# Feed-forwards and the output products ahead of them as plain fp32 matmuls, straight from a landing ring

## The chip, the cores and the metric

The kernel is one program on one core of a Trainium2 chip. The metric is the device time of one execution in microseconds (us), median over several; lower is better. The engines are PE (TensorE), DVE (VectorE), ACT (ScalarE), POOL (GpSimd) and SP (SyncE, which here only issues DMAs). In the profile PEld is TensorE's loading of the stationary operand, recorded apart from the matmul itself.

## What is computed

Two blocks of a transformer, one after the other, on 512 tokens of width 1024. The first block (mixers and routed experts) is not touched. The second has two layers; each is attention, an output product with `w_out`, a residual add, a norm and a feed-forward with a short causal convolution:

```python
def conv_ffn(xn, w_up, conv_w, conv_b, w_down):
    T = xn.shape[1]
    u = xn @ w_up                                   # 512x1024 @ 1024x5632
    u_pad = jnp.pad(u, ((0, 0), (CONV_W - 1, 0), (0, 0)))
    c = sum((conv_w[j] * u_pad[:, j:j + T] for j in range(CONV_W)), conv_b)
    gate, val = jnp.split(c, 2, axis=-1)
    return (jax.nn.silu(gate) * val) @ w_down       # 512x2816 @ 2816x1024

for layer in range(DEPTH):                          # 2
    ...
    h = h + attention(...)                          # ends in  o @ w_out, 512x1024 @ 1024x1024
    h = h + conv_ffn(rms_norm_2(h, f_norm[layer]), f_w_up[layer], ..., f_w_down[layer])
```

Everything is float32.

## The kernel before

The program is a row of stages. A stage (`Stage`) opens its own tiles and semaphores, gives each engine a straight list of instructions, and ends in a barrier (L70); the order on an engine is the order in which the code is written, and nothing reorders it.

**Numbers in two parts.** For the large products the kernel doesn't multiply float32 by float32. It keeps each operand as two tiles of type fp32r (`F32R`): a copy in that type ("hi"; ACT writes it) and the rest ("lo"; DVE subtracts). A product of two operands is then three matmuls, hi by hi, hi by lo and lo by hi, into the same PSUM bank. Other places of the program, which do not change, use plain float32 matmuls, among them the sums by `pair_ones` (L3048, L3062) and the expert products (L2044).

**Attention** of either layer is `paired_attention`. For each of 32 groups (8 pairs of heads by 4 tiles of 128 tokens) DVE's `keep` writes the output twice, as hi (L1590) and lo (L1592). It also brings the first two 1 MB pieces of `w_out` into a landing tile (`Early`).

**The stage between** is `product_norm`. Pieces of `w_out` (4 of 512 rows by 512 columns, two landing slots) are split by ACT (L1106, L1108) and DVE (L1158, L1162). PE takes piece by piece, in each the four token tiles, in each four slices of 128 rows, in each the three matmuls (L1045): 192 matmuls of 128x128 by 128x512. DVE adds to `x` (`keep`, L1135), ACT squares (L1084), ACT and DVE make the root and its inverse, DVE writes the normed rows (L1145), PE turns them with eight transposes for each token tile (`turn_rows`, L1055), ACT writes the turned halves as hi (L1095), DVE as lo (L1151). PE turns tiles 0 and 1 ahead of its last product tile and tiles 2 and 3 behind it. SP also starts the first four chunks of the feed-forward's weights there, and ACT and DVE split two of them.

**The feed-forward** is `conv_ffn`. It has 66 chunks of weights of 128x1024 (512 KB): 44 of `w_up` (gate and value of 22 feature tiles in turn), then 22 of `w_down`. Four landing slots, three slots for split chunks. For each chunk ACT copies to hi (L3466) and DVE subtracts to lo (L3488), two chunks ahead of PE. An up chunk is 24 matmuls (L3437) into one of four banks; DVE convolves from there (L3504, L3505, L3507), ACT applies silu (L3475), DVE multiplies (L3512), and ACT and DVE split the product into `hidden_hi` (L3478) and `hidden_lo` (L3493). A down chunk is 24 matmuls too (L3450), six for each of the four token tiles in the order 2, 3, 0, 1; tiles 0 and 1 use the banks of the up chunks and wait for their convolutions. DVE adds the sums to `x` (L3531). PE waits for the semaphore `split` for each chunk; SP loads again on `split`, two chunks late. In the first layer DVE and ACT also compute angles for the next stage (`side`) in the down part.

Of the kernel before, what the change touches and what calls it, by code (L numbers as in the profile page):

```python
# [1002 lines left out]
def product_norm(nc, parts, w, x, early, bufs, gain, nT, ffn, side):  # L1003


    (oh, ol), (hh, hl) = parts, nT
    wh, wl, xn, row = bufs
    HK, NL, NC = KD // 2, 2, 4
    wv = w.rearrange("(g k p) n -> g p k n", p=P, k=HK)
    chunks = [(c0, g) for c0 in (0, 512) for g in range(2)]  # L1010
    with Stage(nc) as st:
        land, landed = early.land, early.landed
# [3 lines left out]
        hi_ready, split, used = st.sem("w_hi_ready"), st.sem("w_split"), st.sem("chunk_used")  # L1016
        ffn_hi = st.sem("ffn_w_hi_ready")
# [4 lines left out]
        rows_hi, rows_lo = st.sem("halves_hi_ready"), st.sem("halves_lo_ready")  # L1022
# [15 lines left out]
        def _(pe):  # L1038
            def product(c, t):
                g = c % 2  # L1040
                for k in range(HK):
                    if c == 0 and t == 0:
                        pe.wait_ge(split, k + 1)
                    for j, (h, v) in enumerate(((oh, wh), (oh, wl), (ol, wh))):
                        mm = nc.tensor.matmul(ps[c // 2][t][:, :], h[:, g * HK + k, t * P:(t + 1) * P], v[:, c % NL, k, :],  # L1045
                                              start=(g + k + j == 0), stop=(g == 1 and k == HK - 1 and j == 2))
                return mm

            def turn_rows(t):
                pe.wait_ge(normed, t + 1)  # L1050
                if t >= 2:
                    pe.wait_ge(rows_lo, 2 * t - 2)
# [6 lines left out]
            for c in range(NC):  # L1059
                if c:  # L1060
                    pe.wait_ge(split, HK + c)
                for t in range(LT):
                    if c == NC - 1 and t == LT - 1:
                        pe.wait_ge(kept, LT)
                        turn_rows(0)
                        turn_rows(1)
                    mm = product(c, t)
                    if c % 2:
                        mm.then_inc(summed, 1)
                    elif t == LT - 1:  # L1070
                        mm.then_inc(used, 1)
            for t in range(2, LT):
# [3 lines left out]
        def _(act):  # L1076
# [15 lines left out]
            def rows_hi_part(t):  # L1092
                for half in range(2):
                    act.wait_ge(turned, 2 * t + half + 1)
                    nc.scalar.activation(hh[:, half * HK:(half + 1) * HK, t * P:(t + 1) * P],  # L1095
                                         ps[0][2 * (t % 2) + half][:, :].rearrange("p (k n) -> p k n", k=HK), ACT.Copy) \
                        .then_inc(rows_hi, 1)

            for c in range(NC):
                act.wait_ge(landed[c % NL], 16 * (c // NL + 1))  # L1100
                if c == NL:
                    act.wait_ge(used, 1)
                elif c > NL:
                    act.wait_ge(summed, LT)
                for k in range(HK if c == 0 else 0):
                    nc.scalar.activation(wh[:, 0, k, :], land[:, 0, k, :], ACT.Copy).then_inc(hi_ready, 1)  # L1106
                if c:
# [3046 lines left out]
```

## Time and profile before

| | us |
|---|---|
| time, median of 3 | 4164.89 (4163.84 to 4169.29) |
| span of the profiled execution | 4167.8 |
| PE busy in it | 3632.9 (87%) |
| DVE, ACT busy | 1958.1 (47%), 1143.7 (27%) |
| layer 0: product, turn and norm behind it, up, down | 48.4, 8.3, 249.2, 123.5 |
| layer 1: the same | 48.1, 8.3, 242.1, 131.6 |

The profile is of one execution, whose span is 2.9 us over the median. The last two lines are stretches of time between the first matmul of each part and the first of the next. Matmuls are pipelined: one is recorded as lasting longer than the distance to the next, so what a stream of them costs is read from the distance between starts, or from the length of a stretch over the count in it.

### The profile page before, as it was taken

What the parts mean: (1) busy time and instruction counts of PE and PEld (TensorE: products, weight loads), DVE (VectorE), ACT (ScalarE), POOL (GpSimd) and SP (SyncE); (2) the same over time, 40 slices, a digit from 0 to 9 for tenths busy, and PEclk for the clock granted to TensorE, in tenths of its full rate; (3) what the DMA queues carried; (4) which work ended last, traced back from release to release, by engine and by line L of the source; (5) the groups of instructions that cost most, each with busy time, mean ns of one, the idle gap of its engine ahead of it and who ended that gap; (6) DMA issues with size and microseconds to landing.
All of it is one profiled execution on the core that took longest, in us unless ns stands there. A gap on an engine that the chain in (4) does not pass through costs nothing. (4 is left out here: it accounts for less than half of the span.)

```text
span 4167.8 us, 71056 instructions
## 1 busy us (share of the span) xinstructions
PE 3632.9 (87%) x29972; PEld 2565.1 (62%) x29972; DVE 1958.1 (47%) x3688; ACT 1143.7 (27%) x2375; POOL 648.3 (16%) x687
## 2 busy tenths in 40 slices
PE   5978878999979897989769777798899997899999
PEld 4845663444448783858553222396788776677877
DVE  4688751001045556756640000255477445656762
ACT  2124510000023413434310000225432223663221
POOL 0014400111102301525200000014100001430000
PEclk8998888999989998989889999999999998999999
DMA  4142248999941213010269999810123221012322
GB/s 171 58 162 63 77 185 315 394 395 394 394 146 80 89 49 115 4 43 4 95 233 401 402 401 400 309 56 21 63 91 96 91 93 43 22 47 66 96 91 81
DMA packets 195492, 660.04 MB, mean 158 GB/s; under 512 B 27708, under 2 KB 86076, under 8 KB 145368
## 3 DMA queue, kind: packets, MB, share of 16 engines
q1 hardware_dynamic: 182392, 621.16, 39.7%
q0 software_dynamic: 12784, 34.35, 3.2%
q8 instruction: 238, 3.90, 0.4%
q14 instruction: 78, 0.64, 0.0%
HBM read 626.01 MB, written 29.44 MB: 157 GB/s over the span
## 5 line engine op out<-in xcount | busy, mean ns | idle before, releaser
L3488 DVE TENSOR_TENSOR ffn_w_lo<-ffn_landing,ffn_w_hi 128x1024 fp32r<-128x1024 f32 x128 | 156.9, 1226 | 295.7 <-ACT ffn_w_hi L3466 295.7
L3437 PE MATMUL ffn_ps<-ffn_inT_hi,ffn_w_hi 128*128 128x512 f32 x704 | 279.2, 397 | 3.5 <-PEq L70 3.5
L3437 PE MATMUL ffn_ps<-ffn_inT_lo,ffn_w_hi 128*128 128x512 f32 x704 | 278.1, 395 | 0.0
L3437 PE MATMUL ffn_ps<-ffn_inT_hi,ffn_w_lo 128*128 128x512 f32 x704 | 277.4, 394 | 0.0
L2044 PE MATMUL up_ps<-w_quarter,rowsT 128*64 128x512 f32 x1024 | 235.9, 602 | 38.5 <-DMA w_quarter<-in_moe_w 38.4
L2044 PE MATMUL down_ps<-w_quarter,hiddenT 128*64 128x512 f32 x1024 | 236.4, 601 | 32.3 <-DMA w_quarter<-in_moe_w 30.3
L2044 PE MATMUL gate_ps<-w_quarter,rowsT 128*64 128x512 f32 x1024 | 236.6, 608 | 27.6 <-DMA w_quarter<-in_moe_w 18.8
L1960 POOL DMA_INDIRECT summed_dram<-gains_then_rows,part_row x48 | 74.7, 1557 | 932.1 <-DVE gains_then_rows L2174 927.2
L2104 ACT ACTIVATE rowsT<-misc_ps 128x384 f32<-128x384 f32 (+1 forms) x64 | 27.9, 438 | 603.9 <-PE misc_ps L2033 602.3
L2167 DVE TENSOR_TENSOR gain_then_hidden<-up_ps,gain_then_hidden 128x768 f32<-128x768 f32 (+1 forms) x32 | 26.4, 825 | 352.2 <-PE up_ps L2056 181.3
L2044 PEld LDWEIGHTS down_ps<-w_quarter,hiddenT 128*64 128x64 f32 x1024 | 68.6, 136 | 190.5 <-issue 129.9
L3466 ACT ACTIVATE ffn_w_hi<-ffn_landing 128x1024 fp32r<-128x1024 f32 x128 | 134.9, 1054 | 183.3 <-PE ffn_ps L3450 165.5
L2044 PEld LDWEIGHTS up_ps<-w_quarter,rowsT 128*64 128x64 f32 x1024 | 67.8, 137 | 184.0 <-issue 109.3
L2044 PEld LDWEIGHTS gate_ps<-w_quarter,rowsT 128*64 128x64 f32 x1024 | 69.6, 139 | 174.8 <-issue 119.9
L2174 DVE SCALAR_TENSOR_TENSOR gains_then_rows<-down_ps,part_gates,row_gain 128x512 f32<-128x512 f32 (+1 forms) x48 | 30.3, 659 | 311.9 <-PE down_ps L2056 170.4
L1530 ACT ACTIVATE probT<-probT_ps 128x384 f32<-128x384 f32 (+3 forms) x336 | 145.9, 455 | 96.9 <-PE probT_ps L1485 95.4
L2160 DVE COPY hiddenT<-misc_ps 128x512 f32<-128x512 f32 (+1 forms) x48 | 27.4, 599 | 306.1 <-PE misc_ps L2074 306.1
L3437 PEld LDWEIGHTS ffn_ps<-ffn_inT_hi,ffn_w_hi 128*128 128x128 f32 x704 | 133.5, 190 | 34.5 <-issue 4.2
L3437 PEld LDWEIGHTS ffn_ps<-ffn_inT_hi,ffn_w_lo 128*128 128x128 f32 x704 | 133.4, 190 | 31.0
L3437 PEld LDWEIGHTS ffn_ps<-ffn_inT_lo,ffn_w_hi 128*128 128x128 f32 x704 | 133.6, 190 | 29.3
L1567 DVE TENSOR_REDUCE negmax<-score_ps 128x1 f32<-128x128 f32 (+4 forms) x240 | 131.0, 546 | 27.8 <-PE score_ps L1475 26.2
L2112 ACT ACTIVATE gain_then_hidden<-gate_ps 128x768 f32<-128x768 f32 (+1 forms) x32 | 22.6, 705 | 380.2 <-PE misc_ps L2074 360.0
(727 smaller groups left out, 8348.0 us busy)
## 6 DMA issues: line engine op xcount, KB each, us to landing
w_quarter<-in_moe_w SPq DMA_DIRECT2D x384, 1024.0 KB, 18.1
ffn_landing<-in_f_w_up SPq DMA_DIRECT2D x88, 512.0 KB, 3.5
ada_ring<-in_ada_w SPq DMA_DIRECT2D x80, 512.0 KB, 5.4
ffn_landing<-in_f_w_down SPq DMA_DIRECT2D x44, 512.0 KB, 3.5
w_landing<-in_od_w_in SPq DMA_DIRECT2D x13, 1024.0 KB, 6.1
w_landing<-in_a_w_in SPq DMA_DIRECT2D x12, 1024.0 KB, 5.0
ada_landing<-in_ada_w SPq DMA_DIRECT2D x8, 1024.0 KB, 12.5
w_landing<-in_ev_w_in SPq DMA_DIRECT2D x6, 1024.0 KB, 5.7
```

The costliest lines, as they stand in the source:

```text
L1530: nc.scalar.activation(pT[:, i % ST, a:b], pt[k % 2][:, 0:b - a], ACT.Copy).then_inc(tkept, 1)
L1567: nc.vector.reduce_max(mx[:, m:m + 1], score(i, 0, n), AX_X, negate=True).then_inc(maxed, 1)
L1960: nc.gpsimd.indirect_dma_start(out=to, out_offset=bass.IndirectOffsetOnAxis(ap=pidx[:, part, e:e + 1], axis=0), in_=ys[e % 2][:, cols], in ...
L2044: mm = nc.tensor.matmul(out[n * 64:(n + 1) * 64, 0:LW], v[:, k, 0:LR], land[c][:, kk, n * LW:(n + 1) * LW], start=(k == 0), stop=(k == KD ...
L2104: nc.scalar.activation(xs[:, half * HK:(half + 1) * HK, :], misc[half][:, 0:HK * R].rearrange("p (k r) -> p k r", k=HK), ACT.Copy).then_in ...
L2112: nc.scalar.activation(hid[:, 0:W], p1[:, 0:W], ACT.Silu).then_inc(silu_ready, 1)
L2160: nc.vector.tensor_copy(hT[:, :, r0:r0 + r].rearrange("p (n j) r -> p j n r", n=n), misc[part][:, 0:KD * r].rearrange("p (j n r) -> p j n ...
L2167: tt(hid[:, 0:W], p3[:, 0:W], hid[:, 0:W], ALU.mult).then_inc(hid_ready, 1)
L2174: last = nc.vector.scalar_tensor_tensor(out=ys[e % 2][:, cols], in0=py[:, cols], scalar=gall[:, part, e:e + 1], in1=g2r[:, cols], op0=ALU. ...
L3437: mm = nc.tensor.matmul(ps[c % 4][:, :], w[:, c % NP, cols], h[:, k, :], start=(k + i == 0), stop=(k == KD - 1 and i == 2))
L3466: nc.scalar.activation(wh[:, c % NP, :], land[:, c % NL, :], ACT.Copy).then_inc(hi_ready, 1)
L3488: nc.vector.tensor_tensor(wl[:, c % NP, :], land[:, c % NL, :], wh[:, c % NP, :].bitcast(F32), ALU.subtract).then_inc(split, 1)
```

## The change

- All products in question become one float32 matmul each: 64 in `product_norm` in place of 192, 352 up and 176 down in `conv_ffn` in place of 1056 and 528, for each layer. Nothing is split any more: the hi copies of ACT and the lo subtractions of DVE go, for weights, for the attention's output, for the turned rows and for the hidden tiles.
- Matmuls read the weights where the DMA put them. The feed-forward gets a ring of 7 landing slots; PE waits for the DMA's own semaphore, SP loads again on `used`, as soon as PE has done with a slot. `product_norm` has all four pieces of `w_out` resident: two from the attention stage and two that SP loads at once.
- `product_norm` takes the output by halves of 512 columns, in each token tile by token tile with all 8 slices of a tile in a row. `turn_rows(1)` now stands behind the last product tile. The left half of a turned tile is copied by ACT, the right half by DVE.
- `paired_attention` is called with one output tile and does one copy in place of two operations.

```diff
 def product_norm(nc, o, w, x, early, bufs, gain, hT, ffn, side):
+        land = [early.land[:, 0], early.land[:, 1], more[:, 0], more[:, 1]]
         def _(sp):
-            for c in range(NL, NC):
-                c0, g = chunks[c]
-                sp.wait_ge(split, HK + c - NL)
-                sp.dma_start(land[:, c % NL, :, :], wv[g][:, :, c0:c0 + 512]).then_inc(landed[c % NL], 16)
+            for c in range(2, NC):
+                c0, g = chunks[c]
+                sp.dma_start(land[c], wv[g][:, :, c0:c0 + 512]).then_inc(landed[c], 16)
             sp.dma_start(row, gain.partition_broadcast(P)).then_inc(row_landed, 16)
-            ffn.early.load_first(sp)
+            ffn.load_first(sp)
         def _(pe):
-            def product(c, t):
-                g = c % 2
-                for k in range(HK):
-                    if c == 0 and t == 0:
-                        pe.wait_ge(split, k + 1)
-                    for j, (h, v) in enumerate(((oh, wh), (oh, wl), (ol, wh))):
-                        mm = nc.tensor.matmul(ps[c // 2][t][:, :], h[:, g * HK + k, t * P:(t + 1) * P], v[:, c % NL, k, :],
+            def product(half, t):
+                for g in range(2):
+                    c = 2 * half + g
+                    if t == 0:
+                        pe.wait_ge(landed[c], 16)
+                    for k in range(HK):
+                        mm = nc.tensor.matmul(ps[half][t][:, :], o[:, g * HK + k, t * P:(t + 1) * P], land[c][:, k, :],
+                                              start=(g + k == 0), stop=(g == 1 and k == HK - 1))
...
-            for c in range(NC):
-                if c:
-                    pe.wait_ge(split, HK + c)
-                for t in range(LT):
-                    if c == NC - 1 and t == LT - 1:
-                        pe.wait_ge(kept, LT)
-                        turn_rows(0)
-                        turn_rows(1)
+            for half in range(2):
+                for t in range(LT):
+                    if half and t == LT - 1:
+                        pe.wait_ge(kept, LT)
+                        turn_rows(0)
+                    product(half, t)
+            for t in range(1, LT):
+                turn_rows(t)
...
 def conv_ffn(nc, d, layer, x, cst, product, landed, loaded, side=None, out=None):
-    NL, NP, UP = 4, 3, 2 * F_TILES
+    NL, UP = 7, 2 * F_TILES
         def _(sp):
             for c in range(NL, CHUNKS):
-                if c >= NL + AHEAD:
-                    sp.wait_ge(split, c - NL + 1 - AHEAD)
-                sp.dma_start(land[:, c % NL, :], source(c)).then_inc(landed[c % NL], 16)
+                sp.wait_ge(used, c - NL + 1)
+                ffn.load(sp, c)
         def _(pe):
             for c in range(UP):
-                if c >= AHEAD:
-                    pe.wait_ge(split, c + 1 - AHEAD)
+                ffn.arrived(pe, c)
                 if c >= 4:
                     pe.wait_ge(conv, c - 3)
                 for k in range(KD):
-                    cols = slice(k * P, (k + 1) * P)
-                    for i, (w, h) in enumerate(((wh, hh), (wh, hl), (wl, hh))):
-                        mm = nc.tensor.matmul(ps[c % 4][:, :], w[:, c % NP, cols], h[:, k, :],
-                                              start=(k + i == 0), stop=(k == KD - 1 and i == 2))
+                    mm = nc.tensor.matmul(ps[c % 4][:, :], land[:, c % NL, k * P:(k + 1) * P], hT[:, k, :],
+                                          start=(k == 0), stop=(k == KD - 1))
...
                 for t in rows:
-                    for g, w in ((gh, wh), (gh, wl), (gl, wh)):
-                        for n in range(2):
-                            mm = nc.tensor.matmul(ps[2 * t + n][:, :], g[:, j, t * P:(t + 1) * P],
-                                                  w[:, c % NP, n * 512:(n + 1) * 512],
+                    for n in range(2):
+                        mm = nc.tensor.matmul(ps[2 * t + n][:, :], hidden[:, j, t * P:(t + 1) * P],
+                                              land[:, c % NL, n * 512:(n + 1) * 512], start=(j == 0), stop=(j == F_TILES - 1))
```

On PE, at the end of the output product of layer 0 (out_ps_2 and out_ps_3 are the banks of its last two token tiles and of turned halves; ident marks a transpose), there stands before:

```order
L1045 MATMUL out_ps_2_39<-fa_w_hi,fa_out_lo 128x512
L1055 MATMUL out_ps_0_39<-ident,fa_normed 128x128 x4
L1055 MATMUL out_ps_1_39<-ident,fa_normed 128x128 x4
L1055 MATMUL out_ps_2_39<-ident,fa_normed 128x128 x4
L1055 MATMUL out_ps_3_39<-ident,fa_normed 128x128 x4
L1045 MATMUL out_ps_3_39<-fa_w_hi,fa_out_hi 128x512
L1045 MATMUL out_ps_3_39<-fa_w_lo,fa_out_hi 128x512
L1045 MATMUL out_ps_3_39<-fa_w_hi,fa_out_lo 128x512
...
L1055 MATMUL out_ps_0_39<-ident,fa_normed 128x128 x4
L1055 MATMUL out_ps_1_39<-ident,fa_normed 128x128 x4
```

and now:

```order
L1041 MATMUL out_ps_2_39<-fa_w_landing,fa_out 128x512 x8
L1052 MATMUL out_ps_0_39<-ident,fa_normed 128x128 x4
L1052 MATMUL out_ps_1_39<-ident,fa_normed 128x128 x4
L1041 MATMUL out_ps_3_39<-fa_w_landing,fa_out 128x512 x8
L1052 MATMUL out_ps_2_39<-ident,fa_normed 128x128 x4
L1052 MATMUL out_ps_3_39<-ident,fa_normed 128x128 x4
L1052 MATMUL out_ps_0_39<-ident,fa_normed 128x128 x4
L1052 MATMUL out_ps_1_39<-ident,fa_normed 128x128 x4
...
L3386 MATMUL ffn_ps_40<-ffn_inT,ffn_landing 128x512 x352
L3398 MATMUL ffn_ps_40<-ffn_landing,hidden 128x512 x176
```

The turn of token tile 1 moved from ahead of the last product tile to behind it, and the last tile's 12 matmuls (four slices of three) became 8, since a tile's 8 slices now stand together.

On DVE, from the add of the last product tile (L1135, now L1107) to the feed-forward's first convolution, there stands before:

```order
L1151 TENSOR_TENSOR ffn_inT_lo<-out_ps_3_39,ffn_inT_hi 128x4x128
L1135 TENSOR_TENSOR x<-x,out_ps_3_39 128x512
L1139 TENSOR_TENSOR second_squares<-second_squares,first_squares 128x1
L1144 RECIPROCAL inverse_root<-inverse_root 128x1
L1145 SCALAR_TENSOR_TENSOR fa_normed<-x,inverse_root,fa_gain 128x1024
L1151 TENSOR_TENSOR ffn_inT_lo<-out_ps_0_39,ffn_inT_hi 128x4x128
...
L3488 TENSOR_TENSOR ffn_w_lo<-ffn_landing,ffn_w_hi 128x1024 x2
L3504 TENSOR_SCALAR conv_0<-ffn_ps_40,f_conv_w,f_conv_b 128x512
```

and now:

```order
L1122 COPY ffn_inT<-out_ps_1_39 128x4x128
L1107 TENSOR_TENSOR x<-x,out_ps_3_39 128x512
L1111 TENSOR_TENSOR second_squares<-second_squares,first_squares 128x1
L1116 RECIPROCAL inverse_root<-inverse_root 128x1
L1117 SCALAR_TENSOR_TENSOR fa_normed<-x,inverse_root,fa_gain 128x1024
L1122 COPY ffn_inT<-out_ps_3_39 128x4x128
...
L3425 TENSOR_SCALAR conv_0<-ffn_ps_40,f_conv_w,f_conv_b 128x512
```

The copy of tile 0's right half is now all that stands between DVE and the last add (before, four subtractions for tiles 0 and 1); tile 1's copy follows behind the last norm, and no weight is split ahead of the convolution.

## Rows read from the trace of the kernel before

**Rows 1.** The page: busy time of engines, and the chain that ended last by line.

```profile
PE 3632.9 (87%) x29972; PEld 2565.1 (62%) x29972; DVE 1958.1 (47%) x3688; ACT 1143.7 (27%) x2375; POOL 648.3 (16%) x687
PE ffn_ps L3437 6%; PE ffn_ps L3450 3%; ACT ffn_w_hi L3466 0%; DVE conv L3504 0%; DVE conv L3505 0%; DVE conv L3507 0%; DVE conv L3512 0%; DVE x L3531 0%; DVEq L70 0%; DVE ffn_w_lo L3488 0%; ACT conv L3475 0%; ACT hidden_hi L3478 0%; DVEq L3511 0%
```

**Rows 2.** Stretches: start:end, length, busy us and records by engine, granted clock, DMA.

```profile
2957.40:3005.80 48.40, 47.67 (x209) 38.81 (x209) 21.30 (x27) 17.56 (x30) 0.00 (x0) 0.96 0.28 101
3005.80:3014.10 8.30, 3.06 (x17) 2.46 (x17) 5.92 (x10) 3.21 (x8) 0.00 (x0) 0.75 0.00 0
3014.10:3263.30 249.20, 249.20 (x1056) 200.31 (x1057) 176.32 (x215) 71.65 (x88) 0.00 (x0) 0.99 0.31 97
3263.30:3386.80 123.50, 122.92 (x529) 98.80 (x527) 34.73 (x45) 22.45 (x24) 0.00 (x0) 1.00 0.22 69
3732.90:3781.00 48.10, 47.31 (x209) 38.76 (x209) 21.31 (x27) 17.56 (x30) 0.00 (x0) 0.96 0.27 99
3781.00:3789.30 8.30, 3.06 (x17) 2.45 (x17) 5.92 (x10) 3.21 (x8) 0.00 (x0) 0.72 0.00 0
3789.30:4031.40 242.10, 242.10 (x1056) 200.24 (x1057) 172.49 (x210) 68.54 (x86) 0.00 (x0) 0.99 0.31 98
4031.40:4163.00 131.60, 125.71 (x529) 101.19 (x527) 35.89 (x36) 23.87 (x24) 0.00 (x0) 0.97 0.23 74
```

**Rows 3.** Timeline of PE: start, length, line, out<-in, tile, records. Plain float32.

```profile
2036.56 5.40 PE L3048 MATMUL sums_ps<-inverse_root,pair_ones 128*128 128x512 f32 x8 [2.33 <-ACT inverse_root L3075]
2047.34 3.60 PE L3048 MATMUL sums_ps<-squares,pair_ones 128*128 128x512 f32 x8
2050.78 3.60 PE L3062 MATMUL mean_ps<-lora_in,g 128*128 128x512 f32 x8
```

**Rows 4.** Timeline of PE in the up part of layer 0, fp32r.

```profile
3100.22 0.40 PE L3437 MATMUL ffn_ps<-ffn_inT_hi,ffn_w_hi 128*128 128x512 f32 x1
3100.45 0.40 PE L3437 MATMUL ffn_ps<-ffn_inT_lo,ffn_w_hi 128*128 128x512 f32 x1
3100.68 0.39 PE L3437 MATMUL ffn_ps<-ffn_inT_hi,ffn_w_lo 128*128 128x512 f32 x1
```

**Rows 5.** Timeline, end of the attention stage and start of the output product, layer 0.

```profile
2954.91 0.29 DVE L1592 TENSOR_TENSOR fa_out_lo<-out_ps,fa_out_hi 128x128 fp32r<-128x128 f32 x1
2956.03 2.19 ACT L1106 ACTIVATE fa_w_hi<-a_out_landing 128x512 fp32r<-128x512 f32 x4 [2.73 <-PEq L70]
2957.44 0.51 PE L1045 MATMUL out_ps<-fa_w_hi,fa_out_hi 128*128 128x512 f32 x1 [2.90 <-DVE fa_w_lo L1158]
```

**Rows 6.** Timeline, end of the output product and start of the feed-forward, layer 0.

```profile
3000.37 1.04 PE L1055 MATMUL out_ps<-ident,fa_normed 128*128 128x128 f32 x8
...
3005.66 1.28 DVE L1151 TENSOR_TENSOR ffn_inT_lo<-out_ps,ffn_inT_hi 128x512 fp32r<-128x512 f32 x2
...
3006.86 0.68 DVE L1135 TENSOR_TENSOR x<-x,out_ps 128x512 f32<-128x512 f32 x1
...
3010.39 1.97 PE L1055 MATMUL out_ps<-ident,fa_normed 128*128 128x128 f32 x8 [3.49 <-DVE fa_normed L1145]
...
3013.02 0.69 DVE L1151 TENSOR_TENSOR ffn_inT_lo<-out_ps,ffn_inT_hi 128x512 fp32r<-128x512 f32 x1 [0.16 <-ACT ffn_inT_hi L1095]
```

**Rows 7.** Timeline, first down chunk of layer 1.

```profile
4034.18 5.49 SPq L3419 DMA_DIRECT2D ffn_landing<-in_f_w_down  x2
...
4040.86 0.75 DVE L3507 SCALAR_TENSOR_TENSOR conv<-ffn_ps,f_conv_w,conv 128x510 f32<-128x510 f32 x1
...
4041.67 1.22 PE L3450 MATMUL ffn_ps<-ffn_w_hi,hidden_hi 128*128 128x512 f32 x2 [5.89 <-DVE conv L3507]
```

**Rows 8.** DMA issues by tile: KB each, median us from issue to landing.

```profile
ffn_landing<-in_f_w_up SPq DMA_DIRECT2D x88, 512.0 KB, 3.5
```

**Rows 9.** Timeline in the expert stage: plain float32, 64 columns of the array each.

```profile
905.13 1.08 PE L2044 MATMUL gate_ps<-w_quarter,rowsT 128*64 128x512 f32 x4
```

More of the change, by code:

```diff
@@ L1 @@
-from collections import namedtuple
 from contextlib import ExitStack
@@ L1000, in _, with product_norm @@
                 dve.wait_ge(head_gained, len(order))
[L1003 to L1008, printed above, removed]
+def product_norm(nc, o, w, x, early, bufs, gain, hT, ffn, side):
+    more, xn, row = bufs
+    HK, NC = KD // 2, 4
     wv = w.rearrange("(g k p) n -> g p k n", p=P, k=HK)
@@ L1015, in product_norm @@
         ps = [[st.ps(f"out_ps{i}_{t}", [P, 512]) for t in range(LT)] for i in range(2)]
-        hi_ready, split, used = st.sem("w_hi_ready"), st.sem("w_split"), st.sem("chunk_used")
-        ffn_hi = st.sem("ffn_w_hi_ready")
+        land = [early.land[:, 0], early.land[:, 1], more[:, 0], more[:, 1]]
+        landed = early.landed + [st.sem(f"w_landed{c}") for c in (2, 3)]
         summed, kept = st.sem("rows_summed"), st.sem("rows_kept")
@@ L3379, in source @@
                     d["f_w_down"][layer, j * P:(j + 1) * P, :])
-        def buf(name, shape, dt=F32):
-            return ctx.enter_context(nc.sbuf_tensor(f"{name}_{layer}", shape, dt))
-        wh = buf("ffn_w_hi", [P, NP, D], F32R)
-        if side is None:
-            wl = buf("ffn_w_lo", [P, NP, D], F32R)
-        buf("ffn_apart", [P, 96 if side is None else 680])
-        gh, gl = (buf(f"hidden_{n}", [P, F_TILES, SEQ], F32R) for n in ("hi", "lo"))
-        cg = [[buf(f"conv{g}{i}", [P, SEQ]) for i in range(2)] for g in range(2)]
-        if side is not None:
-            wl = buf("ffn_w_lo", [P, NP, D], F32R)
-        early = Early(nc, ctx, f"ffn{layer}", 6 + 4 * layer, [D], [source(c) for c in range(NL)])
-        parts, w_out, out_early, bufs = product
-        product_norm(nc, parts, w_out, x, out_early, bufs, d["f_norm"][layer], (hh, hl),
-                     FeedForward(early, wh, wl, AHEAD, cst["ident"]), side)
+        ffn = FeedForward(land, landed[slots], loaded[slots], source, cst["ident"])
+        o, w_out, out_early, bufs = product
+        product_norm(nc, o, w_out, x, out_early, bufs, d["f_norm"][layer], hT, ffn, side)
         st = ctx.enter_context(Stage(nc))
-        land, landed = early.land, early.landed
         ps = [st.ps(f"ffn_ps{i}", [P, 512]) for i in range(8)]
-        hi_ready = st.sem("w_hi_ready")
-        split = st.sem("w_split")
         used = st.sem("chunk_used")
@@ L3441, in _ @@
                 c = UP + j
-                pe.wait_ge(split, c + 1 - AHEAD)
-                pe.wait_ge(hid, j + 1)
+                ffn.arrived(pe, c)
+                pe.wait_ge(prod, j + 1)
                 for t in rows:
@@ L3532, in _ @@
                 ins.then_inc(row_added, 1)
+        for c in range(NL):
+            loaded[NL * layer + c] += len(range(c, CHUNKS, NL))
 TWO_PI = 2 * np.pi
@@ L4035, in build @@
                    for i, n in enumerate((NT, LT))]
-        landed = [nc.alloc_semaphore(f"quarter_landed{c}", num=Stage.LONG + 56 + c) for c in range(16)]
+        landed = [nc.alloc_semaphore(f"weights_landed{c}", num=Stage.LONG + 56 + c) for c in range(16)]
         loaded = [0] * len(landed)
@@ L4058, in build @@
             side = Positions(nc, c1, d)
-            conv_ffn(nc, d, 0, x, cst, product, side)
+            conv_ffn(nc, d, 0, x, cst, product, landed, loaded, side)
             product = sparse_attention(nc, d, x, cst, side)
-        conv_ffn(nc, d, 1, x, cst, product, out=out)
+        conv_ffn(nc, d, 1, x, cst, product, landed, loaded, out=out)
 def host_inputs(a):
```

208 lines of the change are left out of this document (72 added, 136 removed).

## The prediction

> **What bounds the kernel now.** I read the page first. PE is busy for 87% of the span, no other engine for half of it, and in the chain of work that ended last the matmuls of the feed-forward (L3437, L3450) are the only lines with more than 0% [rows 1]. So the question is whether the stages that change are bound by PE too, and that is read from the stretches, not from the page. In both up parts PE's busy time is the whole stretch, while DVE has 176.3 us of work in 249.2 and ACT 71.7 [rows 2]. The down part of layer 0 is full as well (122.9 of 123.5), that of layer 1 has a hole of 5.9 us [rows 2]: the first down chunk waits for a convolution, which stands on DVE behind the split of weights that landed late, a DMA of 5.49 us [rows 7]. The output products are full too (47.7 of 48.4). Only the 8.3 us between product and feed-forward are a chain over several engines, with PE busy for 3.1 of them.
>
> So in the six long stretches, 843 of the 859 us that the change touches, the time is the number of matmuls by the distance between two of them. The splitting on ACT and DVE, which the change removes, costs next to nothing today: it lies beside PE. What decides is what PE does in place of three fp32r matmuls.
>
> **The price of a product.** An fp32r matmul of 512 columns is one record. Its length is 0.40 us, but the starts lie 0.23 us apart [rows 4]; over the stretches it is 249.2 / 1056 = 0.236, 242.1 / 1056 = 0.229 and 123.5 / 528 = 0.234 us [rows 2]. Three of them, which is what one product costs now: 0.69 to 0.71 us.
>
> A plain float32 matmul of the same size (stationary 128x128, 512 columns moving) exists elsewhere in the program. `spread` is called four times in a row, and the profile shows eight records; the gate product behind it (L3062) is four calls and eight records as well [rows 3]. So one call is two records. The eight records from 2047.34 to the start of the next row at 2050.78 take 3.44 us, 0.430 us each [rows 3]. One plain product: 0.860 us. That is the whole change in a line: 0.86 in place of 0.69 to 0.71 us, for 352 + 176 + 64 = 592 products in each layer, 1184 in all.
>
> **The sum, part by part**, with the stretches of rows 2 as what is there before:
> - Up: 352 x 0.860 = 302.7 us. The stretches start with a slow PE: the granted clock is 0.99 over 249.2 us, so some 2.5 us are lost to its lower level after the wait ahead, and I keep that: 305.2. Layer 0: 305.2 - 249.2 = +56.0. Layer 1: 305.2 - 242.1 = +63.1.
> - Down: 176 x 0.860 = 151.4. Layer 0: +27.9. Layer 1: 151.4 - 131.6 = +19.8; the hole goes, for the convolution of the last up chunk no longer stands behind a split, and PE comes to the banks that need it only after four plain matmuls, 3.4 us; a convolution is three operations, the last of 0.75 us [rows 7], some 2.4 together.
> - Output products: 64 x 0.860 = 55.0, and 1.0 for the one turn that stays ahead of the last tile [rows 6], and 4% of 48.4 us for the clock of 0.96 [rows 2], 1.9: together 57.9. Layer 0: +9.5. Layer 1: 57.9 - 48.1 = +9.8.
> - Start of that stage: PE now waits for ACT and DVE, 2957.44 - 2956.03 = 1.4 us after ACT's first instruction [rows 5]; the new one waits for weights that landed long before. The last lo subtraction of the attention stage (0.29 us, rows 5) goes too. -1.7 for each layer. The other 31 such subtractions of a layer lie beside PE and are worth nothing.
> - Between product and feed-forward, 8.3 us: DVE's last add starts at 3006.86 only because two lo subtractions of 1.28 us are ahead of it [rows 6]; they go, and the add can come some 0.6 us sooner. The chain behind it (square, root, norm) stays. Against that stands the moved turn: the square of tile 3 needs the buffer that `turn_rows(1)` reads, which now comes behind the last product (1.0 us, rows 6), and the last turn waits for tile 1's copy, which DVE does only after the last norm (0.7). At the end, two halves in parallel replace hi-then-lo twice, 3013.02 + 0.69 being when the last was done [rows 6]. From -2 to +1 us; I take -0.8 for each layer, since the removed steps are the more.
> - ACT and DVE in the feed-forward lose the splits: 0. The cover is PE's own time, and PE has more of it now.
> - DMAs: the same 512 KB chunks, each landing after 3.5 us [rows 8], now one per 6.9 us with seven slots in place of four. No wait. The loading of four early chunks becomes seven, in a stage of 58 us with no transfer that anyone waits for. 0.
>
> Sum: 56.0 + 63.1 + 27.9 + 19.8 + 9.5 + 9.8 - 3.4 - 1.6 = +181.1 us. On the profiled span, 4167.8 + 181.1 = 4348.9; the span is 2.9 above the median, so the time is 4164.9 + 181.1 = **4346 us**.
>
> **Bounds of that case.** Below: no time at the lower clock in the four stretches (2 x 2.5 + 2 x 1.9 = 8.8 us), 3 us from the chains between, and 5 for the spread of runs: about 4328. Above: with the place of tiles an fp32r record moves between 0.229 and 0.236 us [rows 2]; the same 0.007 on 2368 records is 16.6 us, and with the spread of runs the case ends near 4368.
>
> **Rivals.**
> - *The stationary operand costs on top.* The stream of rows 3 loads the same weights each time; in the new one each product has others. An fp32r record is 0.229 to 0.236 us apart where half of a plain record is 0.215 [rows 3, 4], so 0.014 to 0.021 per record might be the price of a changing operand, and stay. 2368 x 0.018 = 43 us: 4389 us. Against it: rows 3 have a load ahead of each record too, and it hides behind 0.43 us more easily than behind 0.23.
> - *Records of plain matmuls overlap in a long stream*, the one that ends faster. In the expert stage four such records are done in 1.08 us, 0.27 each [rows 9], and if the feed-forward's did the same the time would be 4346 - 2368 x (0.430 - 0.27) = 3967 us. It decides at 0.430 - 181.1 / 2368 = 0.354 us a record: below that the change is a gain. Against it: those of rows 9 use 64 columns of the array each and can stand side by side; the new ones take all 128, like rows 3, where sixteen in a row keep their distance. The Trainium skill ("TensorE: Matmul & The Clock Gate", Back-to-back issue gap) goes this way further: it gives 131 ns per matmul of 512 columns in a sustained stream of loads and matmuls, against some 216 ns for one alone. By that figure, if a plain record is two such, a product would be about 0.52 us (an estimate) and the kernel some 400 us faster than my sum. The trace speaks against it: 0.23 us is what thousands of fp32r records keep, in just such a stream.
> - *The change doesn't do what it says*: the new matmuls are built as one pass, one record as in rows 4. Then the 2368 records become 1184 of 0.23 and the time is 4346 - 1184 x (0.860 - 0.23) = 3600 us. The tiles are declared float32 as those of rows 3 are, so I give it next to nothing.
> - *A new wait takes PE's time.* The ring, the convolution's banks and the DMAs have margins of several us for each chunk, as above; a stall at each of the two edges from up to down like that of rows 7 would be 6 us each, inside the range's width.
>
> **Chances.** The forecast's case 0.86, with 4328 to 4368; the dearer operand 0.09 (4389); overlap 0.03 (3967); one pass 0.01; 0.01 for a result that can't be told from no change by two errors that meet. A measurement of this kernel tells about 0.2% (8 us) from no change. So slower 0.95, same 0.01, faster 0.04. The range 4326 to 4372 holds the first case and the lower edge of the second.
>
> **What would show it.** In the new profile: 1408 records of up matmuls for both layers' 704 calls, 704 of down, 256 of output product, 0.430 us apart; the up stretches about 305 us long with PE full, the down stretches 151; DVE with less work in them than the 176 us of before; no wait of PE for the landing ring; the output product's stretch about 58 us and the one behind it 7 to 8. If the count of records is right and the distance is 0.45, the second case holds; if the distance is under 0.35, the third. If the up stretch is longer than 352 x twice the distance, there is a new wait, and the forecast is wrong in its step on margins.

## The result, and the profile after

The changed kernel takes 4346.0 us (4339.5 to 4353.4) against 4164.4 us of the kernel before (4162.3 to 4169.3), four runs each: a ratio of 1.0428 with a 95% interval of 1.0409 to 1.0446. It is slower by 182 us, as forecast (4346). The profiled execution of the kernel before was the slowest of its four, 5 us over their median, so the two profiled spans below lie only 177 us apart.

The page of the changed kernel, parts 4 and 5: the chain that ended last by line, and the two groups of feed-forward matmuls (out<-in, tile, records | busy us, mean ns | idle before), then DVE's most frequent wait:

```profile
PE ffn_ps L3386 7%; PE ffn_ps L3398 3%; DVE x L3447 0%; DVEq L69 0%
...
L3386 PE MATMUL ffn_ps<-ffn_inT,ffn_landing 128*128 128x512 f32 x1408 | 608.1, 595 | 2.2 <-PEq L69 2.2
...
L3398 PE MATMUL ffn_ps<-ffn_landing,hidden 128*128 128x512 f32 x704 | 302.5, 592 | 0.0
...
L3425 DVE TENSOR_SCALAR conv<-ffn_ps,f_conv_w,f_conv_b 128x512 f32<-128x512 f32 x88 | 71.3, 810 | 370.9 <-PE ffn_ps L3386 370.9
```

PE is again all of the chain, which the page follows back over the last 10% of the span. The 704 up products are 1408 records and the 352 down products 704: two records for each plain float32 matmul. PE has no idle time ahead of them but 2.2 us at the stages' starts; ACT's copies and DVE's subtractions are gone from the page, and DVE now waits 371 us for PE ahead of its convolutions. The waits of PE from 2959 to 3477 us, that is from layer 0's output product to the end of its feed-forward (total us, times, longest):

```profile
PE out_ps L1052 <- DVE ffn_inT L1122: 2.7, 1, 2.7
PE out_ps L1041 <- PEq L69: 1.2, 1, 1.2
PE ffn_ps L3386 <- PEq L69: 1.1, 1, 1.1
```

None is for the landing ring or for a convolution. Layer 1 has the same three (2.7, 0.7 and 1.1 us).

The same eight stretches as in [rows 2] (start:end, length, busy us and records of PE, PEld, DVE, ACT, POOL, granted clock, DMA share, GB/s), of the changed kernel:

```profile
2959.30:3015.20 55.90, 55.88 (x136) 25.22 (x137) 10.29 (x18) 7.90 (x20) 0.00 (x0) 1.00 0.32 115
3015.20:3022.00 6.80, 2.98 (x25) 2.53 (x23) 4.19 (x7) 2.60 (x7) 0.00 (x0) 0.99 0.00 0
3022.00:3325.80 303.80, 303.77 (x704) 134.62 (x705) 113.77 (x150) 15.11 (x23) 0.00 (x0) 0.99 0.23 75
3325.80:3477.00 151.20, 151.20 (x353) 66.75 (x351) 9.61 (x23) 0.43 (x2) 0.00 (x0) 1.00 0.16 56
3821.60:3877.50 55.90, 55.84 (x136) 25.23 (x137) 10.31 (x18) 7.92 (x20) 0.00 (x0) 1.00 0.29 113
3877.50:3885.20 7.70, 3.89 (x25) 3.23 (x23) 4.19 (x7) 2.59 (x7) 0.00 (x0) 0.79 0.00 0
3885.20:4189.20 304.00, 303.96 (x704) 134.66 (x705) 113.77 (x150) 15.13 (x23) 0.00 (x0) 0.99 0.22 75
4189.20:4340.30 151.10, 151.10 (x353) 66.74 (x351) 6.86 (x10) 0.00 (x0) 0.00 (x0) 1.00 0.18 62
```

The distance between two records can be read from these rows: 151.2 us / 352 = 0.4295, and 303.9 / 704 = 0.4316, in which some 3 us at the lower clock, with 1.5 us lost by it, are contained (704 x 0.4295 = 302.4). The eight stretches together are 1036.4 us long, against 859.5 before: +176.9. Against the sum of the prediction, stretch by stretch (us, layer 0 and layer 1):

| part | before | predicted after | measured after |
|---|---|---|---|
| output product | 48.4, 48.1 | 57.9, 57.9 | 55.9, 55.9 |
| product to feed-forward | 8.3, 8.3 | 7.5, 7.5 | 6.8, 7.7 |
| up | 249.2, 242.1 | 305.2, 305.2 | 303.8, 304.0 |
| down | 123.5, 131.6 | 151.4, 151.4 | 151.2, 151.1 |

The start of the output product, of the changed kernel (timeline: start, length, engine, line, out<-in; in brackets the idle time and what ended it):

```profile
2958.17 0.29 DVE L1537 COPY fa_out<-out_ps 128x128 f32<-128x128 f32 x1 [2.22 <-PE out_ps L1453]
...
2959.32 1.10 PE L1041 MATMUL out_ps<-a_out_landing,fa_out 128*128 128x512 f32 x2 [1.19 <-PEq L69]
```

PE starts 0.86 us after DVE has ended (2959.32 - 2958.46); before, it was 2.24 us (2957.44 - 2955.20), and DVE had one operation more to do [rows 5]. That is the gain of 1.7 us that the prediction named, and it is 1.7 in layer 1 too. The stretch from the end of layer 0's feed-forward to layer 1's output product fell from 346.1 to 344.6 us, by no more than this gain; so the other DVE operations that the attention of that layer lost were worth nothing in the time, as predicted.

So 176.9 - 3.4 = 173.5 us come from the places named, and the profiled spans differ by 177.2 (4345.0 against 4167.8). Nearly all of the other 3.7 us lies ahead of the first output product, and 2.4 of it ahead of the sums of rows 3, which no edit touches: they started at 2036.56 us before and at 2038.93 after. That part isn't steady: over the profiled runs of this study the first product matmul of layer 0 started between 2952.4 and 2962.8 us, whatever the kernel. So 3.7 us is put down to this drift; that it is the drift and nothing else is not shown.

### The profile page after: what moved, and what is told of

It is laid out like the page before. It is cut to its first block and busy times, and to the rows that moved or that the text cites. A ratio compares the mean times of both kernels' runs of the same rounds, so it can differ in the third digit from the quotient of the medians.

```text
span 4345.0 us, 68098 instructions
## 1 busy us (share of the span) xinstructions
PE 3828.1 (88%) x28788; PEld 2349.3 (54%) x28788; DVE 1738.2 (40%) x3426; ACT 962.6 (22%) x2177; POOL 646.1 (15%) x687
## 5 line engine op out<-in xcount | busy, mean ns | idle before, releaser
L3386 PE MATMUL ffn_ps<-ffn_inT,ffn_landing 128*128 128x512 f32 x1408 | 608.1, 595 | 2.2 <-PEq L69 2.2
L3386 PEld LDWEIGHTS ffn_ps<-ffn_inT,ffn_landing 128*128 128x128 f32 x1408 | 268.9, 191 | 340.4 <-issue 340.4
L3398 PE MATMUL ffn_ps<-ffn_landing,hidden 128*128 128x512 f32 x704 | 302.5, 592 | 0.0
L3398 PEld LDWEIGHTS ffn_ps<-ffn_landing,hidden 128*128 128x128 f32 x704 | 133.9, 190 | 168.3 <-issue 168.3
L3425 DVE TENSOR_SCALAR conv<-ffn_ps,f_conv_w,f_conv_b 128x512 f32<-128x512 f32 x88 | 71.3, 810 | 370.9 <-PE ffn_ps L3386 370.9
L3409 ACT ACTIVATE conv<-conv 128x512 f32<-128x512 f32 x44 | 27.7, 629 | 570.4 <-DVE conv L3428 570.4
L3447 DVE TENSOR_TENSOR x<-x,ffn_ps 128x512 f32<-128x512 f32 x16 | 10.3, 684 | 284.4 <-PE ffn_ps L3398 284.4
L297 PE MATMUL ada_ps<-ada_ring,silu_padded 128*32 128x512 f32 x320 | 79.4, 748 | 38.2 <-DMA ada_ring<-in_ada_w 30.6
L2423 POOL TENSOR_TENSOR L_off<-L,levels 128x256 f32<-128x256 f32 x120 | 93.6, 803 | 128.1 <-PE prod_ps L2785 65.6
```

The source lines that it names most:

```text
L297: mm = pe_mm(acc[c0:c0 + 32, :], self.padded[:, 2 * g + k, :], self.ring[:, g, k, :], start=g < 2, stop=g >= 2, tile_position=(0, c0), ski ...
L2423: tt(Lm[g][i % 2][:, :, :], Lr[g][:, :, :], wide(lv[:, n + 1, :]), ALU.mult).then_inc(sm["loff"], 1)
L3386: mm = nc.tensor.matmul(ps[c % 4][:, :], land[:, c % NL, k * P:(k + 1) * P], hT[:, k, :], start=(k == 0), stop=(k == KD - 1))
L3398: mm = nc.tensor.matmul(ps[2 * t + n][:, :], hidden[:, j, t * P:(t + 1) * P], land[:, c % NL, n * 512:(n + 1) * 512], start=(j == 0), stop ...
L3409: nc.scalar.activation(cg[0][j % 2][:, :], cg[0][j % 2][:, :], ACT.Silu).then_inc(silu, 1)
L3425: chain(nc.vector.tensor_scalar(to, src[:, :], fw[:, f, 2:3], fb[:, f:f + 1], ALU.mult, ALU.add))
```

## The experiments

All ratios are to the kernel before, run beside it on the same chip.

**1. Only the kind of matmul changed (before_plain_up).** In the kernel before, one plain matmul of the hi tiles in place of the three; everything else as it was.

```diff
-                    for i, (w, h) in enumerate(((wh, hh), (wh, hl), (wl, hh))):
-                        mm = nc.tensor.matmul(ps[c % 4][:, :], w[:, c % NP, cols], h[:, k, :],
-                                              start=(k + i == 0), stop=(k == KD - 1 and i == 2))
+                    mm = nc.tensor.matmul(ps[c % 4][:, :], wh[:, c % NP, cols].bitcast(F32), hh[:, k, :].bitcast(F32),
+                                          start=(k == 0), stop=(k == KD - 1))
```

> The kernel before with one edit: in the up part of both feed-forwards one plain float32 matmul of the hi tiles (read as float32) stands in place of the three fp32r matmuls. Splits, waits, ring and order stay; the products leave out what the lo tiles add. Theory (time is the number of records by their distance, 0.429 us plain): up stretches of 44 x 16 x 0.429 = 302 us and some 2 us at the lower clock, 304 each in place of 249 and 242, so 4164 + 55 + 62 = 4281, or some 6 less if the hole in layer 1's down part closes since the DMA has more time. Rival (the change's loss comes from ring, order or waits rather than from the matmuls' kind): much less than 100 us slower than the kernel before.

Measured: 4276.7 us, ratio 1.0260 (1.0237 to 1.0284). Its stretches, up and down of layer 0, then of layer 1:

```profile
3014.50:3318.80 304.30, 304.30 (x703) 134.77 (x704) 176.48 (x215) 74.78 (x88) 0.00 (x0) 0.99 0.24 80
3318.80:3442.70 123.90, 123.33 (x530) 99.08 (x528) 34.44 (x44) 22.14 (x23) 0.00 (x0) 1.00 0.21 68
3843.30:4147.90 304.60, 304.59 (x703) 134.98 (x704) 176.40 (x215) 74.83 (x88) 0.00 (x0) 0.99 0.24 80
4147.90:4271.90 124.00, 123.42 (x530) 99.50 (x528) 31.77 (x31) 21.84 (x21) 0.00 (x0) 1.00 0.23 74
```

The up parts are as long as in the changed kernel to 0.6 us, though all splits stand beside them here: DVE is busy for 176 us in one and 114 in the other. So in the up parts, which are 116.5 of the eight stretches' 176.9 us, the loss is the matmuls' kind and neither ring nor order; for the down parts and the output products, which kept their kind here, that rests on the count and the distance. Of the hole in layer 1's down part 0.6 us is left. That it closed because the split has longer before PE comes is likely, but was not tested.

**2. Half the products (up_half).** The changed kernel with four of the eight slices in each up chunk.

```diff
-                for k in range(KD):
+                for k in range(KD // 2):
                     mm = nc.tensor.matmul(ps[c % 4][:, :], land[:, c % NL, k * P:(k + 1) * P], hT[:, k, :],
-                                          start=(k == 0), stop=(k == KD - 1))
+                                          start=(k == 0), stop=(k == KD // 2 - 1))
```

> The changed kernel with 4 of the 8 slices in each up chunk; half of the up products are left out. Theory: PE is the bound with room to spare, a chunk takes 8 x 0.429 = 3.4 us against 2.7 us that DVE needs for it (0.81 + 0.75 + 0.75 and half of 0.69) and some 3.3 us that a 512 KB chunk takes to land with seven slots in flight: up stretches of 151 + 2 us in place of 304, 4346 - 302 = 4044. Rival (DVE or the landing ring is close behind PE): the stretches stay above 160 us each and PE shows waits for DMA or for DVE.

Measured: 4040.3 us, ratio 0.9696 (0.9676 to 0.9716). The up part of layer 0:

```profile
3017.40:3170.30 152.90, 152.90 (x353) 67.72 (x354) 113.74 (x150) 15.05 (x23) 0.00 (x0) 0.99 0.44 148
```

Half the records, half the time, PE full; the 148 GB/s of weights come without a wait. The time of this stage is count by distance even at twice the demand on DVE and DMA.

**3. A shallow ring (ring2).** The changed kernel with two landing slots in place of seven.

```diff
-    NL, UP = 7, 2 * F_TILES
+    NL, UP = 2, 2 * F_TILES
...
-        land = buf("ffn_landing", [P, NL, D])
+        land = buf("ffn_landing", [P, 7, D])
```

> The changed kernel with two landing slots in the feed-forward's ring in place of seven. Theory: a slot is loaded again when PE has done with it and is needed one chunk, 6.9 us, later; the landing takes 3.3 us, so no wait and 4346 within noise. Rival (the ring of seven is what keeps PE fed): up and down stretches longer by the missing part of each landing, at least 1 us x 132 chunks = over 130 us.

Measured: 4342.2 us (4339.5 to 4356.1), ratio 1.0425 (1.0399 to 1.0451), that of the changed kernel. Up and down are 304.0 and 151.0 us long. Of the seven slots, five hide nothing: a chunk lasts PE 6.9 us.

**4. No lo part of the weights (before_no_lo).** The kernel before; ACT's copy itself says that a chunk is split, DVE's subtraction goes, and PE reads the hi tile again where it read lo.

```diff
-                nc.scalar.activation(wh[:, c % NP, :], land[:, c % NL, :], ACT.Copy).then_inc(hi_ready, 1)
+                nc.scalar.activation(wh[:, c % NP, :], land[:, c % NL, :], ACT.Copy).then_inc(split, 1)
...
-                nc.vector.tensor_tensor(wl[:, c % NP, :], land[:, c % NL, :], wh[:, c % NP, :].bitcast(F32),
-                                        ALU.subtract).then_inc(split, 1)
```

> The kernel before without DVE's subtractions for the feed-forward's weights (128 of 1.23 us); the hi tile is used in place of the lo tile, so the products leave out the lo part of the weights. Theory: the splitting lies beside PE and is worth nothing but the 6 us hole in layer 1's down part: 4158 to 4164. Rival (splitting on DVE slows the matmuls' stream or PE waits for it): faster by over 15 us, with a smaller distance between starts.

Measured: 4154.2 us, ratio 0.9964 (0.9949 to 0.9979): 18 us under the 4172 of the runs beside it, 15 by the ratio. The theory missed, since this is more than the hole; the rival's two signs, over 15 us and a smaller distance, came about as good as written. Up of layer 0, down of layer 1:

```profile
3012.50:3254.60 242.10, 242.10 (x1057) 200.20 (x1058) 126.36 (x171) 75.13 (x88) 0.00 (x0) 0.99 0.32 100
...
4022.50:4145.20 122.70, 122.70 (x529) 99.27 (x527) 7.49 (x11) 21.83 (x21) 0.00 (x0) 1.00 0.24 75
```

Layer 1's down part gives 8.9 us (131.6 to 122.7): 5.9 are the hole itself, and the other 3.0 are the clock, for in the kernel before PE ran at the lower level for some 5.9 us right after the hole (granted clock of the part 0.97, now 1.00). The up part of layer 0 gives another 7.1 (249.2 to 242.1), where PE had been full before. So something of the splitting had widened the distance of the matmuls in layer 0. Whether it is the rival's cause, DVE's work, is what experiments 6 and 7 ask.

**5. The convolution ahead of the split (before_swap).** The kernel before with two steps of DVE's loop exchanged.

```diff
-                if c + AHEAD < CHUNKS:
-                    lo_part(c + AHEAD)
                 if 0 < c <= UP:
                     convolve(c - 1)
+                if c + AHEAD < CHUNKS:
+                    lo_part(c + AHEAD)
```

> The kernel before with DVE's order changed in the feed-forward: the convolution of a chunk stands ahead of the split of the chunk two on, not behind it. Theory: the hole of 5.9 us in layer 1's down part comes from a convolution queued behind a split whose weights landed late; it closes and the first down chunk of both layers takes 5.6 us: 5 to 7 us less than the kernel before. Rival (the hole comes from the down weights landing late by themselves): the hole stays in another place and the time is the same.

Measured: 4162.5 us against 4167.8, 12 and 23 runs, ratio 0.9984 (0.9974 to 0.9994). Layer 1's down part, and the place of the hole:

```profile
4034.40:4157.10 122.70, 122.70 (x529) 99.31 (x527) 31.77 (x31) 21.84 (x21) 0.00 (x0) 1.00 0.25 78
```

```profile
4034.61 0.81 DVE L3504 TENSOR_SCALAR conv<-ffn_ps,f_conv_w,f_conv_b 128x512 f32<-128x512 f32 x1 [1.33 <-PE ffn_ps L3437]
...
4037.20 0.63 PE L3450 MATMUL ffn_ps<-ffn_w_hi,hidden_hi 128*128 128x512 f32 x2
...
4037.70 1.22 DVE L3488 TENSOR_TENSOR ffn_w_lo<-ffn_landing,ffn_w_hi 128x1024 fp32r<-128x1024 f32 x1
```

The last convolution starts at once (before, its last step was at 4040.86, rows 7) and PE goes through. The stretch is 8.9 us shorter for a hole of 5.9, again with the granted clock at 1.00 in place of 0.97. This keeps all that the kernel before computes and beats both kernels, by 5 us the one before (3 to 11 by the interval).

**6. The place of the lo tile (before_pad).** The kernel before with `buf("ffn_pad", [P, 8])` ahead of `ffn_w_lo` in layer 0.

> The kernel before with 32 bytes per partition left free ahead of ffn_w_lo in layer 0, so that this tile and the landing tile start at the same offset within 64 bytes as in layer 1. Theory (the place of the lo tile sets the distance of 0.233 us in layer 0's up part, against 0.227 in layer 1): the distance falls to 0.227 and the up stretch from 249 to 242 us, 7 us less. Rival (the place within 64 bytes doesn't matter; what slows layer 0 is something else): 0.233 and the same time.

Measured: 4168.5 us, ratio 1.0001 (0.9992 to 1.0010). Its up part of layer 0 and, for comparison, of layer 1:

```profile
3013.10:3259.90 246.80, 246.80 (x1057) 200.28 (x1058) 175.57 (x214) 69.83 (x87) 0.00 (x0) 0.99 0.31 97
...
3784.60:4026.70 242.10, 242.10 (x1056) 200.25 (x1057) 172.43 (x210) 68.56 (x86) 0.00 (x0) 0.99 0.30 98
```

Both the theory and its rival missed: 246.8 is neither 242.1 nor 249.2. A shift by 32 bytes changes the distance, but the offset within 64 bytes alone isn't what decides. The shift moves the landing tile too, which is allocated behind the lo tile. The 2.4 us can't be seen in the time; they rest on one profile, though the same stretch came out equal to 0.2 us in other kernels that leave it as it is (249.2 and 249.0, and 242.1 to 242.3 in layer 1).

**7. PE doesn't read the lo tile, DVE still writes it (before_read_hi).**

```diff
-                    for i, (w, h) in enumerate(((wh, hh), (wh, hl), (wl, hh))):
+                    for i, (w, h) in enumerate(((wh, hh), (wh, hl), (wh, hh))):
```

> The kernel before where the third matmul of the up part reads the hi tile of the weights in place of the lo tile; ACT and DVE still split everything, so that lo parts of the up weights are left out of the product alone. Theory (the address of the tile that PE loads sets the distance): layer 0's up part falls from 249 to 242 us as it did without the lo parts. Rival (DVE's subtractions beside PE widen the distance): it stays at 249 us.

Measured: 4162.9 us, ratio 0.9991 (0.9973 to 1.0009), so the time alone tells nothing; the stretches do. Up and down of layer 0, and the wait in the first down chunk:

```profile
3018.30:3260.20 241.90, 241.90 (x1057) 200.16 (x1058) 172.48 (x210) 68.58 (x86) 0.00 (x0) 0.99 0.31 98
3260.20:3391.40 131.20, 125.47 (x529) 100.81 (x527) 38.48 (x49) 23.94 (x26) 0.00 (x0) 0.97 0.23 69
```

```profile
3270.26 1.22 PE L3450 MATMUL ffn_ps<-ffn_w_hi,hidden_hi 128*128 128x512 f32 x2 [5.73 <-DVE conv L3507]
```

The distance falls to that of layer 1 although DVE does all its work, so DVE's work alone doesn't widen it; PE must read that tile where it lies. Whether the reading is enough, or needs DVE's writing beside it, was not tested, and what about the place costs 4 to 7 ns a record (246.8 and 249.2 against 242.1 us, over 1056) stays open.

The time stays because the 7.3 us won in the up part are lost in the down part (123.5 to 131.2): PE now reaches the first down chunk before DVE is done with the last convolution, and layer 0 gets the hole that layer 1 had. The slow up part of layer 0 had hidden it. In experiment 4 both gains stayed, since there the split was gone too.

**8. The moved turn (after_turn).** The changed kernel with `turn_rows(1)` back ahead of the last product tile.

```diff
                         turn_rows(0)
+                        turn_rows(1)
                     product(half, t)
-            for t in range(1, LT):
+            for t in range(2, LT):
```

> The changed kernel with the turn of token tile 1 back ahead of the last product tile. Theory: the stretch from the last product matmul to the feed-forward (6.8 us in layer 0, 7.7 in layer 1) loses the wait of tile 3's square for that turn, 0.2 to 0.3 us, and the product's stretch grows by the 1.0 us of the turn; so the move was worth some 0.7 us a layer. Rival (the moved turn lengthens the chain by its whole 1.0 us): the stretch falls by 1 us and both together stay as long as they are.

Measured: 4346.2 us (two runs), ratio 1.0425. Product, and product to feed-forward, layer 1:

```profile
3822.40:3879.20 56.80, 56.73 (x144) 26.08 (x145) 10.30 (x18) 7.91 (x20) 0.00 (x0) 1.00 0.29 111
3879.20:3886.70 7.50, 3.00 (x17) 2.38 (x16) 4.18 (x7) 2.62 (x7) 0.00 (x0) 0.74 0.00 0
```

64.3 us for both against 63.6: the move costs 0.2 us behind the product and saves 0.9 in it, as expected. In layer 0 the changed kernel saves another 0.9 us: there the granted clock of the gap is 0.99 in place of 0.79, and the last eight transposes are done in 1.07 us in place of 1.94. In three of its profiled relatives it was not so (ring2: 7.7 us, 0.79, in layer 0 too), so this is luck of the run: nothing in the edit makes it.

**9 and 10. One fp32r matmul for a product.** If the price of a product is all, the cheap end is the hi-by-hi matmul alone. before_one is before_no_lo with this:

```diff
-                    for i, (w, h) in enumerate(((wh, hh), (wh, hl), (wh, hh))):
-                        mm = nc.tensor.matmul(ps[c % 4][:, :], w[:, c % NP, cols], h[:, k, :],
-                                              start=(k + i == 0), stop=(k == KD - 1 and i == 2))
+                    mm = nc.tensor.matmul(ps[c % 4][:, :], wh[:, c % NP, cols], hh[:, k, :],
+                                          start=(k == 0), stop=(k == KD - 1))
...
-                    for i, (g, w) in enumerate(((gh, wh), (gh, wh), (gl, wh))):
+                    for i, (g, w) in enumerate(((gh, wh),)):
```

> The kernel before with one fp32r matmul, hi by hi, in place of three in the up and down parts, and no lo part of the weights; the products leave out all that the lo tiles add. Theory: 0.23 us a product is no longer PE's bound in the up part: DVE needs 2.31 + 0.35 + 0.34 = 3.0 us a chunk against 1.8 us of PE, so up stretches of 44 x 3.0 = 132 us with PE waiting for DVE; down 176 x 0.232 = 41 us; 4168 - (249 + 242 - 264) - (124 + 132 - 82) = 3767 us. Rival (one fp32r matmul is cheap only beside others; or the DMAs of 512 KB in 1.9 us bind): down stretches over 60 us.

Measured: 3781.9 us, ratio 0.9072 (0.9055 to 0.9088), 15 us over the forecast. Up and down of layer 0, and the wait that is longest in total on PE from 2950 us on (us, times, longest):

```profile
3014.20:3141.40 127.20, 94.09 (x352) 64.94 (x352) 117.99 (x165) 68.07 (x85) 0.00 (x0) 0.98 0.56 181
3141.40:3190.80 49.40, 43.62 (x176) 34.14 (x176) 12.44 (x28) 24.14 (x26) 0.00 (x0) 0.93 0.58 195
```

```profile
PE ffn_ps L3436 <- ACT ffn_w_hi L3465: 66.1, 74, 1.6
```

One such wait (timeline, up part of layer 0):

```profile
3083.74 0.63 ACT L3477 ACTIVATE hidden_hi<-conv 128x512 fp32r<-128x512 f32 x1 [2.10 <-DVE conv L3509]
3084.28 1.04 ACT L3465 ACTIVATE ffn_w_hi<-ffn_landing 128x1024 fp32r<-128x1024 f32 x1
...
3085.37 2.12 PE L3436 MATMUL ffn_ps<-ffn_inT_hi,ffn_w_hi 128*128 128x512 f32 x8 [1.57 <-ACT ffn_w_hi L3465]
```

PE is no longer the bound: busy 94 of 127 us, DVE 118. PE's wait is put down to ACT, but ACT's copy of the weights stands behind its copy of the hidden tile, which has waited 2.1 us for DVE's product. PE stops for 1.6 us once in every pair of chunks, every 5.98 us, and DVE's work for a pair is 2 x (0.81 + 0.75 + 0.75) + 0.69 + 0.68 = 5.99 us. Down came out at 49 us and not 41: PE waits 5.2 to 5.6 us for the last convolution there, and the granted clock of the part is 0.93. To see that it is DVE and not a loop through ACT, its subtraction for hidden tiles was taken out as well (ACT's copy signals `hid` itself):

> before_one also without DVE's subtraction for the hidden tiles (44 of 0.68 us). Theory: with one matmul a product DVE is the bound of the up part, 5.98 us for a pair of chunks of which 0.68 is this subtraction; the pair falls to 5.3 us, the up stretch from 127.2 to some 113 us and the time from 3782 to 3752 us. Rival (the pair is a loop of waits between PE, ACT and DVE of fixed length, or the transfers bind): the stretch stays over 122 us.

Measured: 3747.8 us, ratio 0.8983 (0.8965 to 0.9001).

```profile
3018.40:3134.20 115.80, 94.07 (x353) 64.94 (x353) 106.62 (x146) 68.15 (x85) 0.00 (x0) 0.98 0.62 199
```

The pair fell from 5.98 to 5.37 us for 0.68 us of DVE work less, and DVE's work for a pair is now 5.31 us. DVE is the bound. The stretch is 115.8 us, 3 over the forecast and well under the rival's 122. These two kernels leave out the lo terms, and are no replacement where those are wanted; they show what the third and the second matmul of a product cost.

## Why the prediction was right, point by point

- **What bounds the kernel**: right. Each change of PE's work per product came out in full in the time (experiments 1, 2), and some 62 us of DVE work a layer came and went beside it in the up part (114 against 176 us of DVE in equally long stretches).
- **The price of a product**: right. 0.430 was read from eight records of another stage and is 0.4295 in 352. The two rivals on it fall: the records have other weights each time and lie no further apart than those of rows 3 (no dearer operand), and thousands of them never overlap. Against the first, rows 3 held an argument that the prediction didn't use: the matmuls of L3062 have other weights in each call, and their eight records last as long as those of `spread` (3.60 us). The second was also priced wrong, by a length where a distance was wanted. The stream of rows 9 goes on for 32 records:

```profile
905.13 7.09 PE L2044 MATMUL gate_ps<-w_quarter,rowsT 128*64 128x512 f32 x32
912.15 3.66 PE L2056 MATMUL gate_ps<-w_quarter,rowsT 128*32 128x256 f32 x64
```

That is (912.15 - 905.13) / 32 = 0.219 us each and not 0.27, so the time of that rival was 4346 - 2368 x (0.430 - 0.219) = 3846 and not 3967.
- **Up and down**: 1.2 to 1.4 us over for each up part and 0.2 to 0.3 for the down parts; that is the rounding of 0.4295 to 0.430 (0.4 us in 704 records) and of the clock's loss (2.5 us assumed, some 1.5 there).
- **The hole of layer 1** went, as said, by the mechanism said (experiment 5 closes it alone).
- **Output product**: mis-sized by 2.0 us in each layer. The term of 1.9 us for the lower clock was carried over from before and was not there: the granted clock is 1.00 in the stretch where it had been 0.96. In layer 0 of the kernel before PE had stood idle for 2.9 us ahead of it [rows 5], now for 1.2 (2.4 and 0.7 in layer 1). Whether the shorter stop is why was not tested.
- **Start of that stage**: -1.7 measured, -1.7 predicted.
- **Product to feed-forward**: -0.8 predicted, -1.5 and -0.6 measured; 0.9 of the larger one is the clock, by luck of the run (experiment 8).
- **Splits cost 0**: not quite right for the kernel before, and a step that the argument passed over. The prediction took 0.236 and 0.229 as two prices of the same thing and used the difference as a bound; it is PE's reading of the lo tile where it lies in layer 0 (experiment 7). Without it the up part of layer 0 would have grown by some 62 us, as that of layer 1 did, and not by 54.6. It did not matter for the sum, since that set measured stretches against a count. The upper bound was built on it, though (16.6 us for "the place of tiles"), and the plain records show no such spread.
- The sum of the terms was +181.1 on the span, and the places named gave +173.5; 3.7 us ahead of them filled half of the difference, and the other half, some 4 us, is that the profiled execution of the kernel before was slow for its kernel. That the median is 4346.0 to the tenth is chance; the steps are good to some 8 us.

## What to carry to other kernels

Where a stage is full of matmuls, its time is the count of records by the distance between their starts, and both can be read for a new kind of matmul from a stage of the old kernel that has some of them in a row; here eight were enough. A plain float32 matmul of 512 columns costs 0.86 us and three fp32r matmuls cost 0.69 to 0.71: taking the splitting off ACT and DVE gains little while they stand beside PE, here one hole of 6 us and its clock, and the simpler kernel pays the difference for every product. A change of one part must be looked for in the next: what experiment 7 won in the up part became a hole in the down part, and the time didn't move. Ask first whether all three matmuls are needed: the first alone took 9% off, and 10% with DVE's subtraction for the hidden tiles gone too; by then DVE is the bound.

## What the runs showed of the hardware that was not expected

- The distance between fp32r records depends on where the tiles lie. At the full clock, in the 100 us from 3100 or 3850 us on, it is 0.226 us in layer 1's up part (443 records) and 0.233 in layer 0's (430), 0.226 there too when the third matmul reads another tile, and 0.230 after a shift by 32 bytes. Plain records keep 0.429 to 0.430 us in the down parts of every kernel of this study that has them.
- At the lower clock a plain record lasts exactly two fp32r records. The starts of fp32r matmuls at the beginning of the up part, kernel before, then the weight loads of plain ones, changed kernel:

```profile
3015.09 0.63 PE L3437 MATMUL ffn_ps<-ffn_inT_hi,ffn_w_lo 128*128 128x512 f32 x1
3015.52 0.63 PE L3437 MATMUL ffn_ps<-ffn_inT_hi,ffn_w_hi 128*128 128x512 f32 x1
```

```profile
3023.02 0.34 PEld L3386 LDWEIGHTS ffn_ps<-ffn_inT,ffn_landing 128*128 128x128 f32 x1 [0.52 <-issue]
3023.87 0.34 PEld L3386 LDWEIGHTS ffn_ps<-ffn_inT,ffn_landing 128*128 128x128 f32 x1 [0.52 <-issue]
```

  They lie 0.43 and 0.85 us apart. So a plain product takes there as long as four fp32r matmuls, against the three of the split. At the full clock half of a plain record's distance, 0.215 us, is 5 to 8% less than the 0.226 to 0.233 of fp32r records, so the split loses a part of its lead.
- In all four profiled kernels that start the output product straight from the landed weights (PE idle for 1.2 and 0.7 us ahead of it) the granted clock over its stretch is 1.00 in both layers. In the eight that split them first (idle for 2.9 and 2.4 us) it is 0.95 to 0.97: in the kernel before, PE runs at the lower level for some 3.4 us, from 1 us after the start of the product on. That costs 1.7 us, as much as the shorter wait itself gave. No run changes the stop alone, so that it decides the clock isn't shown.
